# One Transformer layer on eight cores: the first loads in pieces, x reloaded under a kept unit, the compressed branch moved

## The diff under test

- The first tile of x and the first unit come as two transfers each, in turn, each half with a semaphore and a split of its own; the first unit's matmuls in half 0 take all 256 columns where they took 160. Constants not needed at once are loaded after unit 2.
- Unit rk1 is moved to the end of half 0 and the start of half 1 and is loaded and split once. Each x tile is loaded again when the matmuls of rk1 that read it are done, and split four parts later. The retention's order follows.
- The compressed branch gets buffers of its own, and its loads and projections begin after the turn (transposition) of the last delta-net keys and values in half 1; the selection is a second list, begun once the delta net's matrices are done and the queries are there. Own jobs start with nq and rq. All pauses keep their values.

```diff
-RING_ORDER = (4, 5, 2, 3, 0, 1, 6)
+RING_ORDER = (4, 5, 0, 1, 2, 3, 6)
...
-HALF_UNITS = ("vs gk0 gk1 gv0 gv1 cc kk rk0 rv0 rk1 rv1".split(),
-              "rk0 rv0 vs gk0 gk1 gv0 gv1 rk1 rv1 cc kk vw gq0 gq1".split())
-OWN_JOBS = "rz gz rq nz pg0 nq pg1 m0 m5 m1 m3 m2 m4".split()
+HALF_UNITS = ("vs gk0 gk1 gv0 gv1 cc kk rk0 rv0 rv1 rk1".split(),
+              "rk1 rv1 vs gk0 gk1 gv0 gv1 cc rk0 rv0 kk vw gq0 gq1".split())
+TURN_UNIT = len(HALF_UNITS[0]) - 1
+RET_ORDER = ((0, 0), (0, 1), (1, 1), (1, 0))
+OWN_JOBS = "nq rq rz gz nz pg0 pg1 m0 m5 m1 m3 m2 m4".split()
...
-            u = len(units)
-            units.append(name)
+            if units and name == units[-1]:
+                u = len(units) - 1
+            else:
+                u = len(units)
+                units.append(name)
...
-    return [pause("start"), ("nload",), pause("nload"), ("nh", 0), ("nload1",), pause("nload1"), ("nh", 1), ("nload2",), pause("nload2"),
-            ("nkv",), pause("nkv"), ("ncs", 0), ("ncs", 1), pause("ncs"), ("ncexp",), pause("ncexp"), ("ncT", 0), ("ncT", 1), ("nsel",), pause("nsel")]
+    return [pause("start"), ("nload",), pause("nload"), ("nh", 0), ("nload1",), pause("nload1"), ("nh", 1), pause("nload2"), ("nkv",)]
+
+
+def select_steps():
+
+    def pause(step):
+        return ("pause", LATER[step])
+
+    return [("nload2",), pause("nkv"), ("ncs", 0), ("ncs", 1), pause("ncs"), ("ncexp",), pause("ncexp"), ("ncT", 0), ("ncT", 1), ("nsel",), pause("nsel")]
...
-    out += [("x", 0, 0), ("load", 0)] + [("x", 0, t) for t in range(1, HT)] + [("load", 1)]
-    out += [("xs", 0, 0), ("split", 0, 0), ("split", 0, 1)] + [("xs", 0, t) for t in range(1, HT)] + [("start",)]
+    out += [("first", 0), ("first", 1)] + [("x", 0, t) for t in range(1, HT)] + [("load", 1), ("start",)]
+    out += [("xs0", 0), ("split", 0, 0), ("xs0", 1), ("split", 0, 1)] + [("xs", 0, t) for t in range(1, HT)]
...
+                    if u == 2:
+                        out.append(("start2",))
                     if u >= NU - 3:
                         out += [("own_load", n) for n in OWN_FIRST[u - NU + 3]]
                     if u == NU - 1:
                         out += [("own_split", n) for n in OWN_FIRST[1]]
-                if j == 0 and what == 0:
+                if j == 0 and what == 0 and not (half == 1 and u == TURN_UNIT):
                     if u + 1 < NU:
                         out += [("split", u + 1, h) for h in range(2)]
                     else:
                         out += [("own_split", n) for n in OWN_FIRST[0]]
-                if half == 0 and u == len(HALF_UNITS[0]) - 1 and last:
-
-                    out += [("x", 1, t) for t in (2 * what, 2 * what + 1)]
-                    if what == 1:
-                        out.append(("xs", 1, 0))
-                        emit(delta, AT_ONCE["boundary"])
-                        out.append(("xs", 1, 1))
-                        after(2, ("xs", 1, 2))
-                        after(3, ("xs", 1, 3))
+                if half == 0 and u == TURN_UNIT and j % 2:
+                    t = 2 * what + j // 2
+                    out.append(("x", 1, t))
+                    after(4, ("xs", 1, t))
...
-        if name[:2] == "rv" and what == 1:
+        if name[:2] in ("rk", "rv") and what == 1 and all(("part", GROUP_OF[n + name[2], half, 1], 3) in out for n in ("rk", "rv")):
...
-        if ("RO",) in out and ("U", NT - 1, len(LEVELS) - 1) in out and not compress and ("nload",) not in out:
+        if ("turn", 1, 2 * HEADS - 1) in out and not compress and ("nload",) not in out and GROUPS[g + 1][0] not in ("cc",) and half == 1 and name not in ("vs", "gk0", "gk1", "gv0", "gv1", "rk0", "rv0"):
             compress += compress_steps()
+        if ("U", NT - 1, len(LEVELS) - 1) in out and ("nkv",) in out and ("nqT",) in out and not compress and ("nload2",) not in out:
+            compress += select_steps()
...
-        kv_c = room(3 * NMAT * P, 2, 2, CMP_STRIDE // 2, NC)
-        w1 = room(4 * NMAT * P, CMP_LEN // 2, P)
...
+        w1 = early[:, 0:CMP_LEN // 2 * P].rearrange("p (l n) -> p l n", n=P)
...
+        kv_c = sb("kv_c", 2, 2, CMP_STRIDE // 2, NC)
+        kv_flat = kv_c[:].rearrange("p c g r n -> p (c g r n)")
...
+        consts = [(conv_w, "conv_w"), (ident, "ident"), (tri, "tri"), (dt_bias, "dt_bias"), (a_log, "a_log")]
+        consts2 = [(cos_sin, "cos_sin"), (v_decay, "v_decay"), (level_mask, "level_mask"), (norm_w, "norm_w"),
+                   (ret_decay, "ret_decay"), (q_decay, "q_decay"), (row_valid, "row_valid")]
+        all_consts, all_consts2 = 16 * len(consts), 16 * len(consts2)
...
+                if kind == "first":
+                    h = ev[1]
+                    ks = slice(KD // 2 * h, KD // 2 * (h + 1))
+                    sp.dma_start(x_raw[:, 0, ks], io["x_t"][:, 0, ks]).then_inc(first_x[h], 16)
+                    sp.dma_start(w_raw[:, h], io["units"][A_ROW[UNITS[0]]][:, HALF_UNIT * h:HALF_UNIT * (h + 1)]).then_inc(first_w[h], 16)
...
-                    sp.wait_ge(d_full, D_AT["U", NT - 1, len(LEVELS) - 1] + 1)
-                    sp.wait_ge(d_free, max(D_AT["AT",], D_AT["RO",]) + 1)
                     for s in range(2):
                         sp.wait_ge(nsa_stored[s], 16 * 2)
+                    for dst, name in nsa_consts:
+                        sp.dma_start(dst[:], io[name]).then_inc(nsa_consts_loaded, 16)
+                    sp.wait_ge(t_full, T_AT["turn", 1, 2 * HEADS - 1] + 1)
                     sp.dma_start(w1, io["w1"][0]).then_inc(w1_loaded, 16)
-                    for dst, name in nsa_consts:
-                        sp.dma_start(dst, io[name]).then_inc(nsa_consts_loaded, 16)
                     for c in range(2):
...
-                    sp.wait_ge(a_full, A_AT["nh", 1] + 1)
+
+                    sp.wait_ge(d_full, D_AT["U", NT - 1, len(LEVELS) - 1] + 1)
...
-                    if name == HALF_UNITS[half][0] and by_rows and j % 2 == 0:
-                        pe.wait_ge(x_split[half], 2 * what + j // 2 + 1)
-                    elif name == HALF_UNITS[half][0] and not by_rows:
-                        pe.wait_ge(x_split[half], HT)
+                    if name == HALF_UNITS[half][0]:
+                        if half == 0 and (what, j) == (0, 0):
+                            pe.wait_ge(x_split[0], 1)
+                        elif half == 0 and (what, j) == (0, 1):
+                            pe.wait_ge(x_split[0], 2)
+                        elif j % 2 == 0:
+                            pe.wait_ge(x_split[half], 2 * what + j // 2 + 2 - half)
                     if shared(g) and by_rows:
-                        cols = NVS if name == "vs" else UC
+                        cols = NVS if name == "vs" and half else UC
...
+                    elif half == 0 and shared(g) and u == TURN_UNIT and j == 1:
+                        last.then_inc(x_used, 1)
...
-                    act.wait_ge(acc_full, group_number(HALF_UNITS[0][-1], 0, t // 2) + 1)
+                    if t % 2:
+                        act.wait_ge(acc_full, group_number(HALF_UNITS[0][-1], 0, t // 2) + 1)
+                    else:
+                        act.wait_ge(x_used, t // 2 + 1)
...
+                elif kind == "xs0":
+                    ks = slice(KD // 2 * ev[1], KD // 2 * (ev[1] + 1))
+                    act.wait_ge(first_x[ev[1]], 16)
+                    act.activation(x_hi[:, 0, ks], x_raw[:, 0, ks], ACT.Copy).then_inc(x_hi_done, 1)
...
+                        if ev[1]:
+                            act.wait_ge(w_loaded[ev[1] % 2], 16 * (ev[1] // 2 + ev[1] % 2))
+                        else:
+                            act.wait_ge(first_w[ev[2]], 16)
...
-                        if (half, pr) != (0, 0):
-                            dve.wait_ge(d_full, D_AT["RS", half - (pr == 0), 1 - pr] + 1)
-                        if half and pr:
-                            dve.wait_ge(t_full, T_AT["RkT", 0] + 1)
+                        before = RET_ORDER.index((half, pr)) - 1
+                        if before >= 0:
+                            dve.wait_ge(d_full, D_AT["RS", *RET_ORDER[before]] + 1)
+                        if (half, pr) == RET_ORDER[3]:
+                            dve.wait_ge(t_full, T_AT["RkT", RET_ORDER[2][1]] + 1)
```

More of the change, by code:

```diff
@@ L122 @@
 NU = len(UNITS)
+GROUP_OF = {(_n, _half, _what): _g for _g, (_n, _half, _what, _us) in enumerate(GROUPS)}
 OWN_FIRST = ((0, 1), (2, 3), (4, 5, 6))
@@ L536, in build, with after_kv @@
         mixed, x_own, ln_gb = part(0, 2, HS), part(2 * HS, 2, HS), part(4 * HS, 2, D)
-        cmp_s, cmp_pn, ties = part(8 * HS, NH, NC), part(9 * HS, NH, NC), part(10 * HS, 2, 16, 16)
-        beats = part(9 * HS, 2, 16, 16)
         br_tmp = part(14 * HS, HS)
         p_raw = part(15 * HS, 2, P)
[L541 to L546, removed]
+        kv_c = sb("kv_c", 2, 2, CMP_STRIDE // 2, NC)
+        kv_flat = kv_c[:].rearrange("p c g r n -> p (c g r n)")
+        def after_kv(at, *shape):
+            size = int(np.prod(shape))
```

(51 more changed lines are left out.)

43 lines of the change are left out of this document (26 added, 17 removed).

## What the kernel has to compute

```python
def _layer(x, p_i, w_in, conv_w, ...):
    h = x @ w_in
    (ra_q, ra_k, ra_v, ra_z, gd_qkv, gd_beta, gd_a, gd_z,
     ns_q, ns_kc, ns_vc, ns_ks, ns_vs, ns_kw, ns_vw, ns_gate, ns_z, merge) = _split(h, IN_SPLITS)
    ret = _retention(ra_q, ra_k, ra_v)
    o_a = _group_norm(ret) * silu(ra_z)
    gq, gk, gv = _split(silu(_causal_conv(gd_qkv, conv_w)), ...)
    o_b = _rms_norm(_gated_delta_net(gq, gk, gv, beta, g), gdn_norm_w) * silu(gd_z)
    o_c = _nsa(ns_q, ns_kc, ns_vc, ns_ks, ns_vs, ns_kw, ns_vw, ns_gate, ...) * silu(ns_z)
    g_a, g_b, g_c = split(sigmoid(merge), 3)
    mixed = g_a * (o_a @ w_br_a) + g_b * (o_b @ w_br_b) + g_c * (o_c @ w_br_c)
    ple = sigmoid(x @ w_ple_gate) * (p_i @ w_ple)
    return _layer_norm(ALPHA * x + mixed @ w_out + ple, ln_g, ln_b)

def _nsa(...):                      # 8 heads of 64, two groups of keys
    kc_b, vc_b = compress(k_c, ...), compress(v_c, ...)   # gelu(blocks @ w1) @ w2, 63 blocks of 32 tokens
    o_cmp = softmax(mask(q @ kc_b)) @ vc_b                # its weights rank the 64-token blocks
    o_slc = softmax(q @ keys of the 8 best blocks) @ their values
    o_win = softmax(q @ keys of the last 256 tokens) @ their values
```

## Where the time went without the edit

| what | value |
|---|---|
| time, median of 3 runs | 708.29 us (704.02 to 709.08) |
| profiled execution, time | 705.98 us |
| its span, slowest core (6) | 704.2 us |
| spans of cores 0 to 7 | 695.2, 699.5, 702.2, 667.9, 696.7, 673.5, 704.2, 701.7 us |
| mean granted clock of cores 0 to 7 | 0.899, 0.883, 0.893, 0.944, 0.888, 0.937, 0.892, 0.886 |
| busy on core 6 | TensorE 605.8 us (86%), VectorE 408.3 (58%), ScalarE 282.0 (40%), GpSimd 77.4 (11%) |
| bytes moved on core 6 | 82.33 MB, mean 117 GB/s |

### Its profile

How to read it: one execution, slowest core, us unless ns; L and a number is a source line. 1 busy time by engine, 2 the same in 40 slices (tenths; PEclk the granted TensorE clock), 3 DMA queues, 4 the chain that set the end, 5 groups by cost and what they waited for, 6 DMA issues and landing times.

```text
span 704.2 us, 8749 instructions; the slowest of 8 cores (667.9 to 704.2 us)
## 1 busy us (share of the span) xinstructions
PE 605.8 (86%) x3401; PEld 512.1 (73%) x3401; DVE 408.3 (58%) x781; ACT 282.0 (40%) x406; POOL 77.4 (11%) x103
## 2 busy tenths in 40 slices
PE   3999979993999689997988499897898798999974
PEld 3978759993999678896777387676686466768853
DVE  4167755459843356776249966764748994222165
ACT  4155335325032234425224275651757382232242
POOL 0000003622440000032410112000000200000000
PEclk9999999998899989999998789999999896555589
DMA  8231231245311102132064564367996480000041
GB/s 252 75 116 61 100 114 60 72 141 189 57 64 60 60 2 110 70 105 75 16 179 180 146 225 158 128 206 173 331 287 236 140 252 27 0 1 0 0 168 41
DMA packets 41672, 82.33 MB, mean 117 GB/s; under 512 B 24608, under 2 KB 25632, under 8 KB 38048
## 3 DMA queue, kind: packets, MB, share of 16 engines
q1 hardware_dynamic: 36160, 50.85, 23.7%
q10 hardware_dynamic: 5472, 30.94, 12.5%
HBM read 78.62 MB, written 3.15 MB: 116 GB/s over the span
## 4 chain that ended last, share of the span: by engine, by line
PE 54%; DVE 20%; DMA 11%; ACT 7%; issue 3%; SPq 2%; POOL 1%; ACTq 0%; DVEq 0%; POOLq 0%
PE acc L802 11%; PE acc L804 10%; PE acc L803 10%; DMA w_raw_sb<-units 9%; DVE w_lo_sb L1374 5%; PE bank_d L1096 4%; PE bank_d L1080 3%; ACT w_hi_sb L1205 3%; DVE steps_sb L1465 3%; DVE steps_sb L1463 3%; PE bank_a L1086 3%; DVE x_lo_sb L1374 2%; SPq L701 2%; PE bank_t L825 2%; PE bank_d L1098 1%
## 5 line engine op out<-in xcount | busy, mean ns | idle before, releaser
L1374 DVE TENSOR_TENSOR w_lo_sb<-w_raw_sb,w_hi_sb 128x1024 fp32r<-128x1024 f32 x92 | 112.5, 1252 | 77.1 <-ACT w_hi_sb L1205 76.6
L802 PE MATMUL acc<-w_hi_sb,x_hi_sb 128*128 128x256 f32 (+2 forms) x378 | 125.0, 331 | 29.7 <-DVE w_lo_sb L1374 18.0
L1205 ACT ACTIVATE w_hi_sb<-w_raw_sb 128x1024 fp32r<-128x1024 f32 x92 | 92.7, 1051 | 110.5 <-DMA w_raw_sb<-units 96.0
L804 PE MATMUL acc<-w_hi_sb,x_lo_sb 128*128 128x256 f32 (+2 forms) x378 | 120.2, 318 | 0.0
L803 PE MATMUL acc<-w_lo_sb,x_hi_sb 128*128 128x256 f32 (+2 forms) x378 | 120.1, 318 | 0.0
L802 PEld LDWEIGHTS acc<-w_hi_sb,x_hi_sb 128*128 128x128 f32 x378 | 79.4, 210 | 35.0 <-issue 17.6
L802 PE MATMUL acc<-x_hi_sb,w_hi_sb 128*128 128x512 f32 (+2 forms) x224 | 89.3, 398 | 5.6 <-DVE w_lo_sb L1374 5.2
L803 PE MATMUL acc<-x_lo_sb,w_hi_sb 128*128 128x512 f32 (+2 forms) x224 | 85.6, 382 | 0.0
L804 PE MATMUL acc<-x_hi_sb,w_lo_sb 128*128 128x512 f32 (+2 forms) x224 | 85.6, 382 | 0.0
L803 PEld LDWEIGHTS acc<-w_lo_sb,x_hi_sb 128*128 128x128 f32 x378 | 79.5, 210 | 2.4 <-issue 0.5
L804 PEld LDWEIGHTS acc<-w_hi_sb,x_lo_sb 128*128 128x128 f32 x378 | 79.2, 210 | 2.8
(11 more groups left out here) (313 smaller groups left out, 959.5 us busy)
## 6 DMA issues: line engine op xcount, KB each, us to landing
w_raw_sb<-units ACTq DMA_DIRECT2D x23, 1024.0 KB, 4.9
w_raw_sb<-halves SPq DMA_DIRECT2D x38, 512.0 KB, 5.0
x_raw_sb<-halves SPq DMA_DIRECT2D x29, 512.0 KB, 4.6
x_raw_sb<-x_t SPq DMA_DIRECT2D x4, 512.0 KB, 10.8
w_raw_sb<-units SPq DMA_DIRECT2D x2, 1024.0 KB, 11.5
x_raw_sb<-x_t ACTq DMA_DIRECT2D x4, 512.0 KB, 6.1
w_raw_sb<-halves ACTq DMA_DIRECT2D x4, 512.0 KB, 3.7
area_sb<-w SPq DMA_DIRECT2D x2, 1024.0 KB, 6.4
```

What stands on the lines that cost most here:

```text
L802: mm(dst, left_hi, right_hi, start=first, stop=False, skip_group_check=True)
L804: return mm(dst, left_lo, right_hi, start=False, stop=last, skip_group_check=True)
L1205: act.activation(w_h, w_r, ACT.Copy).then_inc(w_hi_done, 1)
L1374: dve.tensor_tensor(w_l, w_r, w_h.bitcast(F32), ALU.subtract).then_inc(w_split, 1)
```

## Forecast, written ahead of the run

TensorE was taken to bound most of the kernel (605.8 us busy of 704.2). Gains of 4 + 5 + 9 + 8 = 26 us, less 2 us for the delta chain, gave 708 - 24 = 684 us, range 664 to 701.

## On the chip

Run time went up by 1.7%.

The kernel after takes 721.12 us (median of 4 runs, 715.47 to 722.99) against 708.66 us before (4 runs, 704.02 to 709.08; the 708.29 of the table above is the median of three of them): ratio 1.0166, interval 1.0109 to 1.0224. The change makes the kernel slower by about 12 us where 24 us were expected to be won.

The account below looks back on a forecast made before the run.

Parts of the forecast that it names:

- the start: First loads and first unit: half-size pieces bring the first matmul to about 8 us (4 us), 256-column matmuls win 5 us.
- the turn between the halves: TensorE's 11.6 us wait for split x: tile-by-tile reload under a unit whose weights stay wins 9 us.
- the end: Attention after the earlier compressed branch: about 13 steps leave the half-clock lump, 6 us, and 2 us for the transfers.
- the price of the change to the delta net's chain: Delta chain: 2 us given up, its pauses kept and TensorE reaching its steps sooner.
- the other side: Turn and after: busy VectorE and four rotations hold TensorE, moved steps wait in queues, low clock; 715 us, slower chance 0.05.
- Its third part: Attention, within the 715 us case: the low clock covers more of it; no size of its own.

## Review

### Why the prediction was wrong

It said 684 us; the kernel takes 721.12 (708.66 before, ratio 1.0166, interval 1.0109 to 1.0224). Of its terms the start (9 us) held, the turn between the halves (9 us) failed, the end (8 us) came larger than counted, and the price of the change to the delta net's chain, put at 2 us, failed badly.

**The main cause: steps put between the delta net's last steps in the in-order queues.** The prediction took 2 us off for the delta net's chain, since its pauses were kept, and treated the other steps that moved as work in idle time. These steps (the sparse attention's selection of blocks, and the retention's queries and output) now lie among the delta net's last ones, a chain that goes back and forth between TensorE and VectorE while the projections of the core's own rows, the own jobs, run on TensorE. In the own jobs TensorE's idle time and what the low clock cost rose from 24.1 + 6.6 us to 37.6 + 13.9 us (means over the eight cores of one profiled execution): 20.8 us lost where 2 were allowed.

Two runs show what the order of the steps costs. With only the selection begun later, at the job m0, the kernel took 703.69 us (ratio to before 0.9908, interval 0.9873 to 0.9944), 17 us less than after: the selection's 22 VectorE operations, 10.3 us, had stood ahead of an operation for which TensorE then waited 8.8 us. With the job rq (the retention's queries) put third instead of second besides, and nq (the sparse attention's queries) fifth instead of first, the kernel took 691.7 us (0.9764, 0.9713 to 0.9816), 12 us less again: rq brings the retention's output into the same queue. The wait of TensorE for that VectorE operation was 2.9 us before (mean of the cores), 14.4 in after, and 4.9 and 1.6 in these two runs; idle time and low-clock cost in the own jobs fell to 22.0 + 5.1 us in the last. The two orders cost some 29 us; the rest of the change together is worth about 17 us in the faster direction.

Not all of the 29 us is waiting. In the mean of the cores the last run is 23.0 us shorter than after: 9.1 us less idle time, 14.8 less low clock (most of it in the attention block), and 0.9 more work. With the selection late only 3 of the 16 us that are won by m0 are left at the last job before the attention, since the selection now runs between the two; the rest of that gain comes from a higher clock in the attention. That the order of the steps brings this is measured; by what way it does is open.

**The end.** 8 us were expected from compressed branch and attention starting earlier. The attention block went from 93.1 to 78.8 us in after and to 71.3 and 70.0 in the two runs named, its low-clock cost from 28.2 to 17.8, 6.6 and 4.7 us. By the kernel's own list 10 steps of attention left the block, not the 13 counted (57 before, 47 after); in the two runs 50 steps are in it, and it is shorter still. So the clock, and not the number of steps, made most of the difference. That the gain is larger than the 8 us was luck as far as the sum goes. The moved projections cost time where they now are: at the last of them in half 1 (kk) the kernel after is 18.8 us behind before, and 0.5 us with the whole branch put back; that is moved work (no loss) and 7 us of new idle time (5.4 to 12.4; 9.5 with the branch put back, so some of it isn't the branch's). The kernel with the whole compressed branch put back took 719.05 us, no clear difference to after. So the early branch alone neither caused the loss nor, in after's order, paid.

**The turn between the halves.** 9 of the 11.6 us for which TensorE waits there were expected from loading x again tile by tile. The idle time stayed, 10.9 to 11.5 us in the mean; the wait was 8.6 us on core 5. The term failed since it took the load for what ends the wait: the tiles' high parts were ready at 154.7 us and VectorE came to the low parts at 161.84, behind substitution steps of the delta net. The kernel before waits for the same engine: high parts ready at 168.6 us, low parts begun at 175.45. With those steps held back the wait fell to 3.7 us and the first result of half 1 was 12.5 us earlier than before, but the delta net was late and the kernel took 724.12 us. The row that should have given this away was on the table: VectorE 15.05 of 16 us busy at the turn. The prediction used it only as the way to the other side, with a chance of 0.05.

**The start.** 9 us expected, 7 to 8 measured, and with the loads in pieces and the 256 columns alone the kernel took 701.92 us (0.9863, 0.9816 to 0.9909). The split was off: the first matmul comes 2.7 us sooner in the mean of the cores (1.9 between the slowest ones, 9.93 against 11.81), not 4, and only about 1 us of that shows in the second result; the wider matmuls alone bring that result 6.9 us forward where 5 were counted. The Trainium skill, TensorE: Matmul & The Clock Gate, Part 1: The HAM clock gate, says that the throttled state is the default and activity releases it. At the start the traces agree that the low rate comes first; with 160 columns the rate doubled only after 35 us, 3.5 us into the 512-column matmuls that followed, with 256 by 15 us.

**What stood as the other side** was named right in kind ("moved steps wait in the in-order queues", 715 us) and given far too small a chance. Its third part, a low clock over more of the attention, did not come: the low clock cost 17.8 us there instead of 28.2. Every term of the sum but the 2 us was a stretch of TensorE; none asked which VectorE step of a running chain stands behind the moved ones.

One thing stays open. Own jobs in the old order, with nothing else undone, took 723.66 us although it regained 25 us by the job pg1. There the exp of the compressed scores stood behind ScalarE splits that waited for loads, TensorE waited 10.4 us for it, and five of eight cores ran the attention at half clock for 85 us or more, as before the change; the attention block was 92.2 us long. So the two costs don't simply add; that the order of rq costs 12 us is measured with the selection late, not by itself, and nq's place changed with it.

### What to carry to other kernels

Before moving a block of steps in a statically ordered kernel, list on each in-order engine what will stand directly behind it, and price the block's whole run there against the chain that waits: with 10 us of VectorE work between two steps of a serial chain the kernel was 17 us slower than with the same work a few jobs later, part of it through a lower clock afterwards. At a wait, look at the last engine in the relay, not the transfer that starts it: here data was ready 7 us before VectorE reached it. Test a compound change by taking its orders apart one by one; two orders that cost 29 us hid gains of 17.

### What the runs showed of the hardware

The attention block's granted clock takes two courses in one program, from core to core. In the kernel before, core 6 takes 704.2 us, and from 608 to 624 us it shows TensorE busy 16.00 of 16 us at clock 0.50, with 51 matmuls. Core 3 of the same execution, its span and the same window (us, then busy time and matmuls of TensorE, weight loads, VectorE, ScalarE, GpSimd; clock, DMA share, GB/s):

```profile
core 3: 667.9 us, clock 0.944
```

```profile
608.00:624.00 16.00, 14.25 (x99) 11.54 (x98) 5.14 (x22) 6.60 (x14) 0.00 (x0) 0.99 0.01 2
```

Core 3 does 99 matmuls there, and its span is 36 us shorter. On core 6 the low clock lasts from 586 to 671 us, on core 3 from 576 to 586 and 624 to 637. With the selection begun at m0, and with the job rq third besides, no core had the long stretch (27 us at most); core 1 of the first of these two runs in the same window:

```profile
608.00:624.00 16.00, 15.50 (x97) 11.39 (x95) 9.78 (x33) 6.61 (x14) 0.00 (x0) 1.00 0.16 49
```

That is nearly the same busy share as core 6 of before, and nearly twice the matmuls. So "busy" says little of the work done, and the low clock cost the attention block 28.2 us in the mean of before's cores and 4.7 with rq third, where the block is also shorter (93.1 and 70.0 us). It isn't one execution's chance: in each execution of the kernel before at least two cores, mostly four or more, have a mean clock under 0.90, and in the five with rq third no core is under 0.905. Why a core recovers its clock in the block or not was not found. The Trainium skill, Perfetto Trace Analysis, Matmul Optimizations, says that the matmul engine "dynamically scales power based on utilization, so it's important that matmuls execute back-to-back in batches". The own jobs agree (10.43 of 16 us busy and clock 0.68 at 512 us in the kernel after, 14.23 and 1.00 at 448 us with rq third), the attention block doesn't: there TensorE is shown as busy without a gap at 0.50.

The width of a narrow matmul costs little here. In these projections each matmul has its own load of 128x128 weights. Those of 160 columns follow each other every 0.21 us at the low rate (start of before) and every 0.11 us at the high one (half 1 of before), those of 256 columns every 0.21 and 0.12 us.
